# Two-layer hybrid block: row norms inside the attention, Silu written with Tanh, and the experts in seven passes

## The chip, the cores and the metric

One core of one Trainium2 chip runs the whole kernel. The metric is device time of one execution in microseconds; the lower, the better. Engines are named as the profile does: PE is TensorE, DVE is VectorE, ACT is ScalarE, POOL is GpSimd, SP is SyncE, which issues the loads.

## The reference

Two layers on one sequence of 256 tokens, model width 1024, everything float32. Each layer has a mixer of three branches (a gated linear recurrence, sparse attention with compressed, selected and window parts, a gated convolution), each with a row norm of its own, and then a mixture of 16 experts, of which each token takes two:

```python
for l in range(DEPTH):                                   # 2 layers
    mod = silu(c) @ ada_w[l] + ada_b[l]                  # six vectors: shifts, scales, gates
    h = rmsnorm(x, norm1_g[l]) * (1.0 + sc1) + sh1
    p = h @ w_in[l]                                      # split into the branches' inputs
    y = concat([rmsnorm(y_lru), rmsnorm(y_att), rmsnorm(y_cnv)])   # y_cnv = silu(layernorm(conv(.)))
    x = x + g1 * (y @ w_out[l])
    h2 = rmsnorm(x, norm2_g[l]) * (1.0 + sc2) + sh2
    # one group of four by argmax, two of its four experts by top_k, softmax weights
    x = x + g2 * sum_e comb[e] * (silu(h2 @ w_gate[e]) * (h2 @ w_up[e])) @ w_down[e]
```

An expert has three matrices of 1024 x 512, 2 MB each: 6.3 MB, 201 MB for the 32 experts of both layers. With these inputs the tokens of the 14 experts that are sorted (numbers 2 to 15) are, largest first, 47, 47, 46, 42, 39, 35, 25, 25, 23, 23, 22, 21, 17, 16 in layer 0 and 69, 56, 47, 38, 34, 30, 29, 23, 23, 22, 22, 21, 19, 18 in layer 1; experts 0 and 1 have 51 and 33, and 28 and 33.

## The kernel before

Weights come through a ring of six slots of 2 MB in SBUF. SP issues all loads in the order of the program (`load`, line 1779, for what stands ahead of the experts, `load_expert`, line 1784, for the experts, two 1 MB transfers for an item), and each load first waits for the last product that read its slot. So the ring runs ahead of PE by at most six items.

Ahead of the attention PE makes the projections, the recurrence's and the convolution's products and the compressed keys and values. ACT computes Tanh, Gelu, the recurrence's root, Silu of the convolution (1109, from its layer norm `cacc`) and the two row roots (1113, 1115, from row sums that PE makes with ones, 476). Each change of function on ACT loads a table (ACT_TABLE_LOAD). DVE computes the scan, the value blocks `vblk` (1590, the compressed values spread by head), the recurrence's row norm (1595, 1597) into `yT`, and then enters the attention. The attention is a software pipeline of ten steps over two token tiles and four head pairs: on PE, step i makes scores (509), a part of the modulation of later stages (439, in eight steps of layer 0 and in four of layer 1), the turned weights of step i-1 (521) and the values of step i-2 (534); at the start of a token tile come the compressed scores (500). On DVE, step i makes maxima (1303) and copies (1332); after step 2 it calls `between`, the convolution's row norm (`conv_rows`, 1603, 1605).

The experts run in passes. A pass has 128 token rows in four quads of 32; a quad is one expert's or a part of one. PE's matmuls have 32 rows each, one per quad, so a pass has the same products for any split. Before there are eight passes of two experts: pass 0 takes experts 0 and 1, whose weights are loaded ahead of the routing; pass i from 1 on takes rank i-1 and rank 14-i in the order of token numbers, with 96 and 32 rows in passes 1 to 4 and 64 and 64 in 5 to 7. A pass has six items in the ring, g0 g1 u0 u1 d0 d1 (gate, up, down, each in two halves of the contraction). On PE a pass is: gate product (615), scatter of the pass before (656, its results back to token rows), selection (586, 590), up product (615), gathering of the next pass's rows (568), transpose (627), columns (579), down product (639). In the last three passes scatter and selection stand ahead of the gate product. Ahead of the last pass PE, ACT, DVE and SP read a flag: if an expert has more tokens than its rows (`cap`), `dense_pass` runs all 16 experts on all tokens.

Before the first pass DVE finds each token's experts, copies the gathered rows of pass 0 (1352), turns them (1208) and then ranks the experts (1663 to 1703). `order` (1703) is what SP waits for to know which expert to load from pass 1 on.

```python
def tiles(i):
    return (0, 0, 0, 1) if 1 <= i <= 4 else (0, 0, 1, 1)

for i in range(NPAIR):
    late = i >= NPAIR - 3
    if not late:
        up(l, i, "g")
    if i:
        scatter(l, i - 1)
```

Of the kernel before, what the change touches and what calls it, by code (L numbers as in the profile page):

```python
# [27 lines left out]
P = 128  # L28
# [17 lines left out]
NPAIR = NX // 2  # L46
# [11 lines left out]
def layout(fields):  # L58

    at, out = 0, {}  # L60
    for name, n in fields:
# [9 lines left out]
                        ("half", 4)])  # L71
# [7 lines left out]
def constants():  # L79
# [24 lines left out]
    for i in range(NPAIR):  # L104
        for e in range(2):
            cap[2 + (i - 1 if e == 0 else NS - i) if i else e] = width(i, e)
    put("cap", np.tile(cap, (P, 1)))
    half = [p // QUAD < 2, p // QUAD >= 2, p // QUAD < 3, p // QUAD >= 3]
# [29 lines left out]
def tiles(i):  # L138

    return (0, 0, 0, 1) if 1 <= i <= 4 else (0, 0, 1, 1)  # L140
# [43 lines left out]
ITEMS = [kind + str(2 * i + e) for i in range(NPAIR) for kind in "gud" for e in range(2)]  # L184
# [22 lines left out]
def build(nc, d, out):  # L207
# [4 lines left out]
    with ctx:  # L212
# [47 lines left out]
        lamb = sb("lamb", [P, L, 6])  # L260
        ltmp = sb("ltmp", [P, L, 12])
# [11 lines left out]
        wslot = sb("wslot", [P, 4])  # L273
# [19 lines left out]
        def pair_of(i, natural, ranked):  # L293

            if i == 0:
                return by_tile(natural)[:, :, 0:2]
            return by_tile(ranked)[:, :, i - 1:NS - i + 1:NS - 2 * i + 1]
# [7 lines left out]
        osum = arena[:, 2048:2560]  # L305
        scmp = hT[:, 4, 0:NH * NCMP]
# [74 lines left out]
        def _(pe):  # L381
# [97 lines left out]
            def compressed(l, t):  # L479

                b = act_job("ocmp", l, t)
                wait_drained("pcT", l, t)
                mm(b[:, :], pcT[0:NH * NCMP, :], vblk[:, :, :].rearrange("p a b -> p (a b)"),
                   start=True, stop=True).then_inc(q["act_full"], 1)

            def attention(l):
# [52 lines left out]

                for i in range(TT * NP + 2):  # L540
# [41 lines left out]
            def selection(l, i):  # L582
# [6 lines left out]
                for t in range(TT):  # L589
                    last = mm(b[:, TT * P:TT * P + 2], sel32[:, t, :], pair_of(i, "we", "wer")[:, t, :],  # L590
# [3 lines left out]
            def weights(l, i, kind, m):  # L594

                arrived(l, kind + str(2 * i + m))
                halves = slot_of(l, kind + str(2 * i + m))[:, :].rearrange("p (e n) -> p e n", e=2)
                return [halves[:, e, :] for e in tiles(i)]

            def half_used(l, i, kind, last):  # L600

                last.then_inc(q["half_done"], 1)
                used[l, kind + str(2 * i)] = ("half_done", n("half_done"))

            def up(l, i, kind):

                b = (act_job if kind == "g" else dve_job)(kind, l, i)
                for k in range(KD):
                    if k % 4 == 0:
                        w = weights(l, i, kind, k // 4)  # L610
                        if kind == "g":
                            wait_drained("gather", l, i, k // 4)
# [4 lines left out]
                    if k == 3:  # L617
                        half_used(l, i, kind, last)
                last.then_inc(q["act_full" if kind == "g" else "dve_full"], 1)
                used[l, kind + str(2 * i + 1)] = written[kind, l, i]  # L620
# [9 lines left out]
            def down(l, i):  # L630

                wait_drained("hidT", l, i)
                for m in range(2):
# [11 lines left out]
                    if m == 0:  # L645
                        half_used(l, i, "d", last)
                used[l, "d" + str(2 * i + 1)] = ("down_done", n.now("down_done"))

            def scatter(l, i):

                for h in range(2):
                    pe.wait_ge(q["ysl_ready"], n("ysl_ready"))
                    for t in range(TT):
                        b = dve_job("scatter", l, i, t, h)
                        for part in range(2):
                            last = mm(b[:, :], selT[i % 2][:, t, :], ysp[:, part, h * CH:(h + 1) * CH],  # L656
                                      start=(part == 0), stop=(part == 1))
                        last.then_inc(q["dve_full"], 1)
# [43 lines left out]
            for l in range(L):  # L702
# [99 lines left out]
                b = act_job("lru_rms", l)  # L802
                pe.wait_ge(q["lru_sq"], n("lru_sq"))
                sum_rows(b, thr, "act_full")
                b = dve_job("vblk", l)
                wait_drained("vcmp", l)
                rep = C("rep", NCMP).rearrange("p (a b) -> p a b", a=2)
                for h in range(NKV):
                    last = mm(b[0:NH * NCMP, 0:HD], rep[:, h, :], vcmp[:, h, :], start=(h == 0), stop=(h == NKV - 1))
                last.then_inc(q["dve_full"], 1)  # L810
                b = act_job("conv_rms", l)
                pe.wait_ge(q["conv_sq2"], n("conv_sq2"))
                sum_rows(b, csq, "act_full")
                wait_drained("kcmp", l)
                wait_drained("kcat", l, 1)
                wait_drained("vblk", l)
# [71 lines left out]
                for i in range(NPAIR):  # L888
                    if i == NPAIR - 1:
# [1030 lines left out]
```

## Time and profile before

| | us |
|---|---|
| median of 3 runs | 895.46 (895.11 to 899.37) |
| profiled execution | 895.9 |
| its span | 894.1 |
| PE busy | 811.3 (91%) |
| DVE busy | 391.7 (44%) |
| ACT busy | 233.9 (26%) |
| DMA, mean over the span | 328 GB/s, 293.54 MB |

The span is what the profile sees; 1.8 us of the profiled execution lie around it. Layer 0 runs to about 460 us, layer 1 from there. In each layer the attention stands at about 134 to 181 us (563 to 605 in layer 1), the experts at 231 to 460 (654 to 884). Times in the rows are us from the span's start. A view by window gives, for a stretch, each engine's busy time and number of instructions, the clock that PE was granted as a share of 2.4 GHz, the mean busy share of the 16 DMA engines and the bytes moved. The chain of waits names what the end depended on, piece by piece. A timeline's row has in brackets how long the engine had been idle, and what released it.

### The profile page before, as it was taken

How to read it: one execution, taken by the hardware profiler on the slowest of the kernel's cores; microseconds unless marked ns; L12 is line 12 of the kernel's file. 1: busy time of each engine (PE TensorE's matmuls, PEld its weight loads, DVE VectorE, ACT ScalarE, POOL GpSimd, SP SyncE). 2: the span in 40 equal slices, each digit the busy share in tenths (PEclk: the TensorE clock that was granted, in tenths of full speed). 3: DMA queues.
4: the chain of work that ended last, by engine and by line, in shares of the span. 5: the costliest groups of instructions: out<-in, count | busy, mean ns of one | idle time of the engine just before them, and what ended most of it. 6: DMA issues, size and time to landing. Idle time of an engine off the chain costs nothing.

```text
span 894.1 us, 14047 instructions
## 1 busy us (share of the span) xinstructions
PE 811.3 (91%) x5680; PEld 428.6 (48%) x5680; DVE 391.7 (44%) x1005; ACT 233.9 (26%) x525; POOL 0.5 (0%) x5
## 2 busy tenths in 40 slices
PE   3599999997999999999869999899799999999984
PEld 0387864654443443343338786474434344334331
DVE  0368456746532332331233846684653233333123
ACT  1431175604121110111031107570412111111103
POOL 0000000000000000000000000000000000000000
PEclk9899999999899999999999999899989999999998
DMA  8999569944499999999997755970449999999992
GB/s 330 387 384 327 188 230 388 402 205 188 158 421 420 421 421 420 420 420 420 418 388 260 263 188 172 392 285 1 188 191 421 421 420 421 420 421 420 420 395 75
DMA packets 77215, 293.54 MB, mean 328 GB/s; under 512 B 4308, under 2 KB 14676, under 8 KB 52568
## 3 DMA queue, kind: packets, MB, share of 16 engines
q1 hardware_dynamic: 76992, 292.01, 82.9%
q8 instruction: 49, 0.80, 0.4%
q10 hardware_dynamic: 152, 0.54, 0.2%
q14 instruction: 22, 0.18, 0.1%
HBM read 291.49 MB, written 1.05 MB: 327 GB/s over the span
## 4 chain that ended last, share of the span: by engine, by line
PE 82%; ACT 6%; DVE 5%; SPq 3%; issue 2%; DMA 2%; DVEq 0%; ACTq 0%
PE bank L615 25%; PE bank L639 13%; PE bank L393 13%; PE bank L835 6%; PE bank L568 4%; PE bank L656 4%; PE bank L439 3%; PE bank L534 2%; PE bank L579 2%; PE bank L403 2%; DMA ring<-w_in_in 2%; PE bank L509 2%; SPq L1779 1%; PE bank L521 1%; PE bank L627 1%
## 5 line engine op out<-in xcount | busy, mean ns | idle before, releaser
L615 PE MATMUL bank<-ring,arena 128*32 128x512 f32 x2048 | 226.0, 595 | 1.9 <-DVE arena L1208 1.9
L615 PEld LDWEIGHTS bank<-ring,arena 128*32 128x32 f32 x2048 | 65.3, 110 | 145.5 <-issue 145.3
L393 PE MATMUL bank<-hT,ring 128*128 128x256 f32 x512 | 113.1, 380 | 1.9 <-DMA ring<-w_in_in 1.6
L639 PE MATMUL bank<-ring,hidT 128*32 128x512 f32 x1024 | 113.2, 594 | 1.4 <-ACT hidT L1012 1.4
L393 PEld LDWEIGHTS bank<-hT,ring 128*128 128x128 f32 x512 | 96.8, 190 | 20.3 <-issue 5.7
L439 PE MATMUL bank<-ring,scz 128*32 128x512 f32 x384 | 54.1, 687 | 20.8 <-DMA ring<-ada_w_in 20.8
L1376 DVE TENSOR_TENSOR arena<-bank,arena 128x512 f32<-128x512 f32 x16 | 11.1, 692 | 135.1 <-issue 85.8
L639 PEld LDWEIGHTS bank<-ring,hidT 128*32 128x32 f32 x1024 | 31.6, 110 | 70.5 <-issue 67.0
L1382 DVE SCALAR_TENSOR_TENSOR raw<-bank,wslot,grow 128x512 f32<-128x512 f32 x32 | 24.0, 751 | 90.9 <-PE bank L639 90.9
L1398 DVE TENSOR_TENSOR x<-bank,x 128x512 f32<-128x512 f32 x64 | 40.2, 685 | 50.1 <-PE bank L656 49.8
L835 PE MATMUL bank<-ring,yT 128*128 128x512 f32 x128 | 56.0, 593 | 0.0
L656 PE MATMUL bank<-ysp,selT 128*128 128x512 f32 x128 | 38.6, 446 | 17.4 <-DVE ysp L1389 8.8
L1509 DVE SCALAR_TENSOR_TENSOR cacc<-vp,param,cacc 128x256 f32<-128x256 f32 x120 | 47.9, 482 | 0.1
L984 ACT ACTIVATE xn<-bank 128x512 f32<-128x512 f32 x16 | 9.6, 597 | 135.0 <-PE bank L568 135.0
L998 ACT ACTIVATE ysp<-raw 128x512 fp32r<-128x512 f32 x32 | 20.2, 630 | 94.3 <-DVE raw L1382 94.3
L656 PEld LDWEIGHTS bank<-ysp,selT 128*128 128x128 f32 x128 | 23.8, 205 | 39.0 <-issue 17.0
L1006 ACT ACTIVATE arena<-bank 128x512 f32<-128x512 f32 x16 | 9.6, 597 | 122.9 <-PE bank L615 122.9
L835 PEld LDWEIGHTS bank<-ring,yT 128*128 128x128 f32 x128 | 23.9, 190 | 27.7 <-issue 27.7
L439 PEld LDWEIGHTS bank<-ring,scz 128*32 128x32 f32 x384 | 11.7, 118 | 50.9 <-issue 37.6
L1126 ACT ACTIVATE xn<-xn,mx 128x128 f32<-128x128 f32 (+1 forms) x64 | 28.5, 445 | 24.7 <-DVE mx L1208 24.7
L990 ACT ACTIVATE arena<-bank,cols,amul 128x128 f32<-128x128 f32 x64 | 24.0, 456 | 20.5 <-PE bank L579 20.5
L1208 DVE TENSOR_SCALAR arena<-bank,amul,cols 128x128 f32<-128x128 f32 x64 | 21.9, 405 | 13.3 <-PE bank L579 13.3
(249 smaller groups left out, 859.5 us busy)
## 6 DMA issues: line engine op xcount, KB each, us to landing
ring<-moe_w_gate_in SPq DMA_DIRECT2D x64, 1024.0 KB, 16.0
ring<-moe_w_up_in SPq DMA_DIRECT2D x64, 1024.0 KB, 17.2
ring<-moe_w_down_in SPq DMA_DIRECT2D x64, 1024.0 KB, 15.0
ring<-ada_w_in SPq DMA_DIRECT2D x24, 2048.0 KB, 15.3
ring<-w_in_in SPq DMA_DIRECT2D x8, 2048.0 KB, 18.6
ring<-w_out_in SPq DMA_DIRECT2D x4, 2048.0 KB, 20.6
ring<-cmp_k_w_in SPq DMA_DIRECT2D x2, 2048.0 KB, 15.6
ring<-cmp_v_w_in SPq DMA_DIRECT2D x2, 2048.0 KB, 11.1
```

Source lines behind the costliest of these rows:

```text
L393: last = mm(b[:, at + i * S:at + (i + 1) * S], w[:, k, c0 + i * P:c0 + (i + 1) * P], hT[:, k, :], start=(k == 0), stop=(k == KD - 1))
L439: last = mm(b[o:o + 32, :], scz[:, k, :], w[:, k, :], start=(k < 4), stop=(k >= 4))
L568: last = mm(b[:, :], sel[:, t, :], part[:, t, h * CH:(h + 1) * CH], start=(part is xnh and t == 0), stop=(part is xnl and t == TT - 1))
L615: last = mm(b[o:o + QUAD, :], xg[:, k, o:o + QUAD], w[j][:, (k % 4) * CH:(k % 4 + 1) * CH], start=(k == 0), stop=(k == KD - 1))
L639: last = mm(opsum[h][o:o + QUAD, :], hidT[i % 2][:, at:at + QUAD], w[c][:, j * D + h * CH:j * D + (h + 1) * CH], start=(m == 0 and j == 0) ...
L656: last = mm(b[:, :], selT[i % 2][:, t, :], ysp[:, part, h * CH:(h + 1) * CH], start=(part == 0), stop=(part == 1))
L835: last = mm(out[h, t][:, :], yT[:, k, t * P:(t + 1) * P], w[:, k, :], start=(k == 0), stop=(k == 5))
L990: last = A(xg[:, k, :], b[:, (k - 4) * P:(k - 3) * P], ACT.Identity, bias=cols[:, 2, k:k + 1], scale=amul[:, 1, k:k + 1])
L1126: last = A(seg, seg, ACT.Exp, bias=mx[:, h, 2 + ty:3 + ty], accum_out=sums[:, t, 1 + ty, h:h + 1])
L1382: step(V.scalar_tensor_tensor(ys[:, h * CH:(h + 1) * CH], opsum[h][:, :], wslot[:, 2:3], grow[:, h * CH:(h + 1) * CH], ALU.mult, ALU.mult) ...
L1398: step(V.tensor_tensor(dst, b[:, :], dst, ALU.add), "dve_free")
L1509: step(V.scalar_tensor_tensor(cacc[:, ct, :], vp[:, ct, j:j + S], cw[:, ct, j:j + 1], cacc[:, ct, :], ALU.mult, ALU.add), "conv_sum" if j ...
```

## The change

Four things, in the same kernel.

- **Seven passes.** A table `PASSES` gives for each pass the expert of each quad and the ranks. Pass 1 takes four experts (ranks 7 to 10) with 32 rows each and twelve items; passes 2 to 4 take two with 96 and 32 rows (ranks 0 and 13, 1 and 12, 2 and 11); passes 5 and 6 two with 64 (3 and 4, 5 and 6). Pass 0 is as before. A layer's items stay 48 and keep their order by pass, now gate, up, down, each by half and then by pair of experts.
- **Order within a pass.** `up` and `scatter` work by halves; every pass runs gate half 0, scatter half 0, gate half 1, scatter half 1, selection, up halves.
- **Ranking ahead of the gathered rows** on DVE.
- **Attention.** Silu(v) becomes (tanh(v/2) + 1) v/2: DVE scales the layer norm's result by half the gain and adds half the bias, ACT computes Tanh behind the gates' Tanh, DVE combines. The row sums (`row_sums`) and the value blocks' products (`value_blocks`) move into the attention on PE; on DVE the value blocks come after step 1, the recurrence's row norm after step 2, the convolution's after step 3.

```diff
+PASSES = (((0, 0, 1, 1), None), ((0, 1, 2, 3), (7, 8, 9, 10)), ((0, 0, 0, 1), (0, 13)), ((0, 0, 0, 1), (1, 12)),
+          ((0, 0, 0, 1), (2, 11)), ((0, 0, 1, 1), (3, 4)), ((0, 0, 1, 1), (5, 6)))
+NPASS = len(PASSES)
...
-    return (0, 0, 0, 1) if 1 <= i <= 4 else (0, 0, 1, 1)
+    return PASSES[i][0]
...
+                row_sums()
                 for i in range(TT * NP + 2):
...
+                    if i == 1:
+                        value_blocks()
...
             def weights(l, i, kind, m):
...
+                halves = []
+                for g in range(experts(i) // 2):
+                    arrived(l, (kind, i, m, g))
+                    slot = slot_of(l, (kind, i, m, g))[:, :].rearrange("p (e n) -> p e n", e=2)
+                    halves += [slot[:, 0, :], slot[:, 1, :]]
+                return [halves[e] for e in tiles(i)]
...
-                    late = i >= NPAIR - 3
-                    if not late:
-                        up(l, i, "g")
+                    up(l, i, "g", 0)
                     if i:
-                        scatter(l, i - 1)
+                        scatter(l, i - 1, 0)
+                    up(l, i, "g", 1)
+                    if i:
+                        scatter(l, i - 1, 1)
                     selection(l, i)
-                    if late:
-                        up(l, i, "g")
-                    up(l, i, "u")
+                    for m in range(2):
+                        up(l, i, "u", m)
...
+                act.wait_ge(q["conv_ln"], n("conv_ln"))
+                A(csq, cacc[:, :, :], ACT.Tanh).then_inc(q["conv_silu"], 1)
                 modulation(l, 3, 0)
...
-                act.wait_ge(q["conv_ln"], n("conv_ln"))
-                for ct in range(2):
-                    last = A(cacc[:, ct, :], cacc[:, ct, :], ACT.Silu, bias=W(l, "lnb")[:, ct:ct + 1],
-                             scale=W(l, "lng")[:, ct:ct + 1])
...
+                for ct in range(2):
+                    do(ts(cacc[:, ct, :], cacc[:, ct, :], lnh[:, ct:ct + 1], lnh[:, 2 + ct:3 + ct], ALU.mult, ALU.add),
+                       "conv_ln" if ct else "dve_steps")
...
+                wait("conv_silu")
+                do(V.scalar_tensor_tensor(cacc[:, :, :], csq, 1.0, cacc[:, :, :], ALU.add, ALU.mult))
+                do(V.tensor_tensor(csq2, cacc[:, :, :], cacc[:, :, :], ALU.mult), "conv_sq2")
...
-                attention(l, between=conv_rows)
+                attention(l, {1: value_blocks, 2: lru_rows, 3: conv_rows})
...
+                ranking(field("n")[:, 2:NX].unsqueeze(1), 1, NS, "lowr", "sgt", "sge", field("at").unsqueeze(1))
...
+                do(V.tensor_copy(order[:, :], field("id")[0:1, :]), "order")
                 gather_rows(l, 0)
                 if l < L - 1:
                     mod_cols(l + 1, 1)
                 gather_columns(l, 0)
-
-                ranking(field("n")[:, 2:NX].unsqueeze(1), 1, NS, "lowr", "sgt", "sge", field("at").unsqueeze(1))
...
-                do(V.tensor_copy(order[:, :], field("id")[0:1, :]), "order")
```

PE in pass 2 of layer 0, around the gate product (`ring` are the slots, `ysp` the results of the pass before). Before:

```order
L615 MATMUL bank0<-ring1,arena 32x512 x16
L615 MATMUL bank0<-ring2,arena 32x512 x16
L656 MATMUL bank4<-ysp,selT1 128x512 x2
L656 MATMUL bank5<-ysp,selT1 128x512 x2
L656 MATMUL bank3<-ysp,selT1 128x512 x2
```

And after:

```order
L655 MATMUL bank0<-ring1,arena 32x512 x16
L698 MATMUL bank4<-ysp,selT1 128x512 x2
L698 MATMUL bank5<-ysp,selT1 128x512 x2
L655 MATMUL bank0<-ring2,arena 32x512 x16
L698 MATMUL bank3<-ysp,selT1 128x512 x2
```

The scatter's first half now stands between the halves of the gate product.

DVE at the routing of layer 0 (`acc` holds the ranking's fields, `xn` the gathered rows). Before:

```order
L1685 COPY acc<-bank 128x16
L1352 COPY xn<-bank 128x512
L1216 TENSOR_REDUCE cols<-bank 128x4 x2
L1219 TENSOR_TENSOR cols<-cols,param 128x8
L1208 TENSOR_SCALAR arena<-bank,amul,cols 128x128 x4
L1663 TENSOR_TENSOR acc<-acc 128x196
```

And after:

```order
L1723 COPY acc<-bank 128x16
L1701 TENSOR_TENSOR acc<-acc 128x196
L1702 TENSOR_TENSOR acc<-acc 128x196
L1703 TENSOR_TENSOR acc<-acc,const 128x196
L1705 TENSOR_TENSOR acc<-acc 128x196
L1706 TENSOR_REDUCE acc<-acc 128x14
L1726 TENSOR_TENSOR acc<-acc,const 128x196
L1732 TENSOR_TENSOR acc<-acc,const 128x196
L1733 TENSOR_REDUCE acc<-acc 128x14
L1736 CAST order<-acc 1x14
L1379 COPY xn<-bank 128x512
```

The whole ranking up to `order` stands ahead of the copy of the gathered rows.

DVE in the attention, around the convolution's row norm (`mx` are row maxima, `hT` holds the compressed scores). Before, within the first token tile:

```order
L1332 COPY arena<-bank 128x256
L1603 RECIPROCAL yT<-yT 128x256
L1605 SCALAR_TENSOR_TENSOR yT<-cacc,param,yT 128x256 x2
L1303 ISA xn,mx<-bank,const 128x128
L1303 ISA mx 128x1
```

And after:

```order
L1235 TENSOR_SCALAR mx<-mx 128x2
L1359 COPY arena<-bank 128x256
L1641 RECIPROCAL yT<-yT 128x256
L1643 SCALAR_TENSOR_TENSOR yT<-cacc,param,yT 128x256 x2
L1314 TENSOR_TENSOR hT<-bank,const 128x4x15 x2
L1317 TENSOR_REDUCE cmx<-hT 128x8
L1318 TENSOR_TENSOR hT<-hT,cmx 128x120
```

The convolution's row norm now stands a step later, directly ahead of the second token tile's compressed scores.

## Rows read from the trace of the kernel before

**Rows 1.** By window: stretch, length, busy time by engine, clock, DMA share, GB/s.

```profile
290.00:320.00 30.00, 29.64 (x248) 11.88 (x241) 8.93 (x19) 4.98 (x10) 0.00 (x0) 1.00 1.02 421
...
138.00:140.00 2.00, 2.00 (x14) 0.46 (x16) 1.36 (x10) 1.16 (x6) 0.00 (x0) 0.50 1.04 382
```

**Rows 2.** Chain of waits in pass 2 of layer 0: start us, us, what.

```profile
284.93 6.87 PE bank L615 x64
...
301.62 2.06 PE bank L568 x8
...
305.64 7.00 PE bank L639 x64
```

**Rows 3.** Expert loads (line 1784): second up item, next-to-last pass, layers 0 and 1.

```profile
L1784 SPq DMA_DIRECT2D ring<-moe_w_up_in x2: 332/358/384, 386.4 to 386.8; - x2
...
DMA to landing us min/median/max: 20.4/21.9/23.4
...
L1784 SPq DMA_DIRECT2D ring<-moe_w_up_in x2: 332/358/383, 810.1 to 810.6; - x2
...
DMA to landing us min/median/max: 19.7/21.2/22.8
```

**Rows 4.** Chain of waits: first gate products, next-to-last down products, scatter behind the branch.

```profile
231.37 7.07 PE bank L615 x64
...
419.60 7.05 PE bank L639 x64
...
430.93 3.66 PE bank L656 x8
...
654.08 8.12 PE bank L615 x64
...
843.36 7.05 PE bank L639 x64
```

**Rows 5.** Timeline of DVE at the routing of layer 0: start us, us, what.

```profile
227.33 0.69 DVE L1352 COPY xn<-bank 128x512 f32<-128x512 f32 x1 [3.88 <-PE bank L568]
...
234.17 0.16 DVE L1703 CAST order<-acc 1x14 int32<-1x14 f32 x1
```

**Rows 6.** Timeline of SP: the first loads behind the ranking, layers 0 and 1.

```profile
235.89 3.58 SPq L1784 DMA_DIRECT2D ring<-moe_w_gate_in  x4
...
658.99 4.26 SPq L1784 DMA_DIRECT2D ring<-moe_w_gate_in  x4
```

**Rows 7.** Timeline of PE at the start of layer 0's attention.

```profile
134.11 1.53 PE L500 MATMUL bank<-kcmp,raw 64*128 64x15 f32 x16
137.22 1.08 PE L509 MATMUL bank<-kcat,raw 64*128 64x256 f32 x4 [1.58 <-DVE hT L1287]
138.23 3.19 PE L439 MATMUL bank<-ring,scz 128*32 128x512 f32 x16
...
141.98 1.92 PE L439 MATMUL bank<-ring,scz 128*32 128x512 f32 x16
```

**Rows 8.** Timeline of PE: scatter at the start of a late pass.

```profile
398.81 2.25 PE L656 MATMUL bank<-ysp,selT 128*128 128x512 f32 x8 [1.47 <-DVE ysp L1389]
```

**Rows 9.** Chain of waits ahead of layer 0's attention: Silu's table load and Silu.

```profile
129.74 1.28 ACT L1109
131.04 1.09 ACT cacc L1109 x2
```

**Rows 10.** Timeline of DVE ahead of and within the attention, layers 0 and 1.

```profile
128.86 0.69 DVE L1580 TENSOR_TENSOR xn<-xn 128x512 f32<-128x512 f32 x1
...
148.29 1.75 DVE L1603 RECIPROCAL yT<-yT 128x256 f32<-128x256 f32 x1
150.08 1.01 DVE L1605 SCALAR_TENSOR_TENSOR yT<-cacc,param,yT 128x256 f32<-128x256 f32 x2
...
154.44 0.22 DVE L1287 TENSOR_TENSOR hT<-bank,const 128x60 f32<-128x60 f32 x1 [1.39 <-PE bank L500]
...
582.80 0.22 DVE L1287 TENSOR_TENSOR hT<-bank,const 128x60 f32<-128x60 f32 x1 [0.30 <-PE bank L500]
```

More of the change, by code:

```diff
@@ L183 @@
 CMP = ("cmpk", "cmpv")
-ITEMS = [kind + str(2 * i + e) for i in range(NPAIR) for kind in "gud" for e in range(2)]
+PARTS = [[(kind, i, m, g) for kind in "gud" for m in range(2) for g in range(experts(i) // 2)] for i in range(NPASS)]
+ITEMS = [item for part in PARTS for item in part]
 BEFORE = [sum(len(HEADS[i]) + len(ITEMS) for i in range(l)) for l in range(L)]
@@ L594, in weights, with half_used, up @@
             def weights(l, i, kind, m):
[L596 to L612, printed above, removed]
+                halves = []
[4 more added lines that the diff above has]
+                return [halves[e] for e in tiles(i)]
+            def half_used(l, i, kind, m, mark):
+                for g in range(experts(i) // 2):
+                    used[l, (kind, i, m, g)] = mark
+            def up(l, i, kind, m):
+                if m == 0:
+                    (act_job if kind == "g" else dve_job)(kind, l, i)
+                b = bank_of[kind, l, i]
+                w = weights(l, i, kind, m)
+                if kind == "g":
+                    wait_drained("gather", l, i, m)
+                for k in range(4 * m, 4 * m + 4):
                     for j in range(4):
@@ L645, in down, with scatter @@
                     if m == 0:
[L646 to L658, printed above, removed]
+                        last.then_inc(q["half_done"], 1)
+                        half_used(l, i, "d", 0, ("half_done", n("half_done")))
+                half_used(l, i, "d", 1, ("down_done", n.now("down_done")))
+            def scatter(l, i, h):
+                pe.wait_ge(q["ysl_ready"], n("ysl_ready"))
+                for t in range(TT):
+                    b = dve_job("scatter", l, i, t, h)
+                    for part in range(2):
+                        last = mm(b[:, :], selT[i % 2][:, t, :], ysp[:, part, h * CH:(h + 1) * CH],
+                                  start=(part == 0), stop=(part == 1))
+                    last.then_inc(q["dve_full"], 1)
             def dense_pass(l):
@@ L887, in _ @@
                 gather_columns(l, 0)
[L888 to L889 removed]
+                for i in range(NPASS):
+                    if i == NPASS - 1:
                         pe.wait_ge(q["routed"], l + 1)
@@ L963, in scattered @@
             def scattered(l):
-                return {(h, t): drained["scatter", l, NPAIR - 1, t, h] for h in range(2) for t in range(TT)}
+                return {(h, t): drained["scatter", l, NPASS - 1, t, h] for h in range(2) for t in range(TT)}
             def projected():
@@ L1341, in select_tokens @@
                 lo = 0
-                for e in range(2):
+                for e in range(experts(i)):
                     w = width(i, e)
```

174 lines of the change are left out of this document (94 added, 80 removed).

## The prediction

> **What bounds the kernel now.** I read the busy shares in 40 slices first, then the chain of work that ended last, then stretches of it as tables by window and the timelines of single engines.
>
> The middle of each layer's experts is a stretch in which two resources are full at once: from 290 to 320 us TensorE is busy 29.64 of 30 us at full clock and the DMA engines move 421 GB/s at a share of 1.02 [rows 1]. So both prices of a pass matter. On TensorE a pass runs from one gate product to the next: 284.93 to 305.64 + 7.00 = 312.64, 27.7 us [rows 2]. On the DMA side it is six items of 2 MB: at 421 GB/s one item is 2.097 MB / 421 = 5.0 us and six are 30 us. TensorE is the faster one. It starts with a lead of loads to catch up with (the first loads wait for the ranking and the first free slot), so it meets the loads only late. In layer 0 the second up item of the next-to-last pass is issued at 386.4 to 386.8 and lands up to 23.4 us later, at 410.2 [rows 3]; its product ends 4.0 us ahead of the down product at 419.60, at 415.6 [rows 2, 4], and a half product is 3.5, so it began at 412.1. Only 1.9 us lie between landing and use. TensorE ends that pass at 419.60 + 7.05 = 426.65 and layer 1's at 843.36 + 7.05 = 850.41 [rows 4]. These two times are what the expert part of the change can move.
>
> Ahead of the attention the chain alternates between ScalarE and VectorE, and TensorE waits 1.58 us for its first scores [rows 7]. That is the other place.
>
> **The change part by part.**
>
> *Seven passes.* What goes is one TensorE pass, 27.7 us a layer. What doesn't go is weights: 16 experts are 48 items before and after, and 42 items follow pass 0. Pass 1 now has twelve of them, 60 us of loads, on the same 27.7 us of products; TensorE waits there, and from there on each pass has 30 us of loads on 27.7 us of work. So its end is set by landings. Item number 41 (of 0 to 47), the second up item of the next-to-last pass, is the same number in both kernels. By the saturated DMA it lands where it does now, less what the first issue gains (next step). Behind it in the pass stand half a product (3.5), the gather, transpose and columns (305.64 - 301.62 = 4.0) and the down product (7.0): 14.5 us [rows 2]. Down items follow at 5 and 10 us, under those 14.5. The slots don't starve the queue: a slot's load waits for the product six items before it, and with TensorE waiting for landings that product ends some 3.5 us after its own landing, while five further items (25 us) are queued. The tightest slot is that of pass 0's first down item: by the products of [rows 2], freed at about 253.6, when four items of pass 1 have been issued from 234.9 on and the fourth lands at about 257; 3 us are left.
>
> *Ranking ahead of the gathered rows.* VectorE idles 3.88 us ahead of the rows' copy, and the ranking that now ends at 234.17 + 0.16 = 234.33 starts after that copy [rows 5]. Moved into the idle time it is eight operations of about 0.4, 3.2 us, and hides; the cast comes at about 226.7. But the first load needs the slot of the gate product's first half as well: it starts at 231.37 and is free at 231.37 + 3.5 = 234.9 [rows 4]. The first issue goes from 235.89 [rows 6] to 234.9: 1.0 us, not 7.6. In layer 1 the gate product starts at 654.08 at a lower clock and takes 8.12 us [rows 4]; its first half takes the 8.12 less 3.5, free at 658.7 against an issue at 658.99 [rows 6]: 0.3 us.
>
> Sum of the two: layer 0 410.2 - 1.0 + 14.5 = 423.7 against 426.65, **-2.9**. Layer 1: the item of 810.1 to 810.6 lands 22.8 us later, at 833.4 [rows 3]; 833.4 - 0.3 + 14.5 = 847.6 against 850.41, **-2.8**. Together -5.7. The last pass keeps its branch, its products and its 4.3 us of standing TensorE (426.65 to 430.93 [rows 4]) and is taken as equal: its final down item comes 30 us after item 41, ahead of its use.
>
> Bounds: at best the landing gains nothing more and TensorE keeps up exactly, -6; at worst TensorE arrives late by what waits at a low clock cost it (a rival below).
>
> *Scatter between the halves of the gate product.* All passes now run g half, scatter, g half, scatter. The same eight products; the half g (3.5) covers VectorE's and ScalarE's writing of the scattered rows. Now in the late passes TensorE idles 1.47 us for them [rows 8]; that goes, but lies under the landings. Nothing.
>
> *Silu by Tanh.* Silu's own table load of 1.28 and its two operations of 1.09 leave ScalarE's chain ahead of the attention [rows 9]. One Tanh of 128x512 comes in behind the gates' Tanh, without a load of its own; I take 0.6 (two halves took 1.09). It waits for the layer norm, and the modulation's copy and the recurrence's root queue behind it; VectorE does that norm, with two more scalings, ahead of its own wait for ScalarE, so that wait costs nothing, and if it did it would be those two, some 0.9. The Trainium skill (ScalarE: Activation LUTs, What ACT_TABLE_LOAD costs) puts a switch at about 2.7 us with its drain; the row has 1.28 and the next operation 0.02 behind it, so that I don't use the page's figure. By it the sum would be some 2.8 us lower for two layers.
>
> VectorE pays for it ahead of the recurrence: one combining operation and the convolution's square, both 128x512, 0.7 each by the row at 128.86 [rows 10]. The recurrence's square, done at 128.86 + 0.69 = 129.55 now, comes at 131.0. Then on TensorE come two row sums, each taken as the four 128x256 products at 137.22, 1.08, to 133.2, and the compressed scores of 1.53 [rows 7], to 134.7. The first scores now begin at 137.22 since VectorE is in the recurrence's reciprocal and products until then; these move behind the second step of the attention. **So the first scores come at 134.7, 2.5 us earlier.** The 1.58 us of standing TensorE go. Behind them the modulation takes 3.19 with 0.50 of the clock granted from 138 to 140, and the next one 1.92 [rows 1, 7]: 1.3 more, and by the same ratio 0.4 of the scores' 1.08. I take that gain too, 1.7: -4.2 in all.
>
> Given back: the value blocks' products come into the attention, 0.5. The row norms (1.75 + 1.01 = 2.76 on VectorE [rows 10]) each come a step later, the convolution's after step 3, just ahead of the second token tile. In layer 0 VectorE idled 1.39 there [rows 10], and of the other 1.4 a modulation on TensorE (1.92 [rows 7]) covers some; I take half, 0.7, as lost: -4.2 + 0.5 + 0.7 = **-3.0**. In layer 1 VectorE idled 0.30 [rows 10], so 2.5 are new, and no modulation stands at that step: 1.5 lost (the scores that follow hide the rest), and 1.0 for a low clock behind TensorE's new wait: -4.2 + 0.5 + 1.5 + 1.0 = **-1.2**. Sum -4.2. Bounds for a layer: -4.2 (nothing given back) to -1.0 in layer 0 (all of the 2.76 on the path) and +0.8 in layer 1 (the same without a clock gain).
>
> **Sum.** -5.7 - 4.2 = -9.9. The profiled execution has 895.9 (span 894.1 and 1.8 around it): 886.0. The median is 0.44 below that execution, so 885.6.
>
> **The rivals.**
>
> *TensorE lags behind the loads* (0.18). It waits about 6 us in pass 1 and 1 to 2 us several times in each later pass. After the 4.3 us at the branch the eight scatter products took 3.66 us [rows 4], where after 1.47 us of waiting in a busy stretch they took 2.25 [rows 8]. So long waits cost about 1.4 and short ones nothing, which speaks against a lag; for it, after 1.58 us ahead of the attention the clock did fall [rows 1, 7]. If every up item in the late passes ran at half clock, the half product takes 7.0 for 3.5 and the end comes up to 3 us later in each layer: the expert gain is gone, 885.6 + 6 = 891.6. The Trainium skill (TensorE: Matmul & The Clock Gate, HAM oscillation) tells of a matmul loop that waits for its loads and begins each burst cold; it speaks for this rival, the row at 398.81 against it.
>
> *The attention gives it all back* (0.15). If VectorE is the later engine over the steps with the row norms, the attention's end doesn't move: 895.46 - 5.7 = 889.8.
>
> *A pass less is a pass less* (0.02). If the loads were not the limit, 27.7 x 2 would go: 895.46 - 4.2 - 55.4 = 835.9. It needs loads faster than the 421 GB/s of [rows 1] at a share of 1.02.
>
> *Slower: a token list that is too long* (0.02). Ranks 7 to 10 now have 32 slots each instead of 96 or 64. By the reference's routing they have 25 tokens at most in layer 0 and 23 in layer 1, so it holds. One expert with 33 decides: then the dense pass runs, with 16 experts of 6.3 MB at 421 GB/s, 239 us a layer: over 1120. Another 0.02 stand for a slower kernel of another cause.
>
> **How the numbers follow.** The forecast has 0.61. The range goes from 881 (both layers at the better bound of the attention) to 891.5, which takes in the attention's rival and about half of the lag; below and above lie the rest. About 0.5%, 4.5 us, is what a measurement of this kernel can tell from no change, so that the border is at 891.0. Faster: the forecast, the naive pass, most of the attention's rival and half of the lag, 0.85. Same: the rest of these, 0.11. Slower 0.04.
>
> **What would show it.** The down product of the next-to-last pass ends at about 423.7 less the attention's 3.0 in layer 0, since the start of the experts shifts with it; item 41 lands about 14.5 ahead of it. TensorE waits for the loads of pass 1, and the DMA share stays at 1.0 until the last pass. The first scores come 2.5 us earlier and no stretch at 0.50 follows them. Wrong would be: a gap in the DMA share in passes 1 and 2 (slots), the late passes with products of 7 us a half (lag), or an attention whose first scores gain and whose output products don't.

## The result, and the profile after

| | median us (runs) | ratio to before, 95% interval |
|---|---|---|
| before, in the same sittings | 900.5 (12) | 1 |
| changed kernel | 895.21 (12) | 0.9949 (0.993 to 0.9968) |
| forecast | 885.6 | 0.989, as 886.0 / 895.9 |

The kernel before took 900.5 us when it was run again beside the changed one, 5 us more than the median of three that the prediction started from; the ratio is what counts. It says 0.5% faster, 4.6 us of 900.5 (2.9 to 6.3), where 9.9 were forecast: the sign is right, the size twice too large, and 895.21 lies above the range of 881 to 891.5. A part of that is the start: the upper end of the range is 4.0 us below the 895.46 that it was worked out from, and the measured gain is 4.6.

The page of the changed kernel (its profiled execution took 896.36 us, with a span of 894.6) shows first that the limit has moved. The busy line, and the shares of the chain that ended last by engine:

```profile
PE 780.6 (87%) x5228; PEld 412.0 (46%) x5228; DVE 378.4 (42%) x981; ACT 221.0 (25%) x503; POOL 0.5 (0%) x5
...
PE 57%; DMA 29%; ACT 5%; DVE 5%; issue 2%; SPq 2%; DVEq 0%; ACTq 0%
```

TensorE is busy for 30.7 us less. The two passes that went were 55.4; an expert product now takes 625 and 622 ns in the mean (gate and up, down) against 595 and 594 before, as many of them now run at the lower clock. The chain goes through DMA for 29% of the span, against 2% before. To see where a stage gains or loses, I measure three stages between marks that both kernels have: the attention, from the 64 products of 128x256 ahead of it to the first output product; the passes, from the first gate product to the end of the next-to-last pass's down product; the last pass, from there to the end of its down product. In microseconds, layer 0 / layer 1, of one execution each:

| | attention | passes | last pass |
|---|---|---|---|
| before | 61.2 / 56.2 | 195.2 / 196.3 | 32.0 / 31.7 |
| before, second trace | 61.2 / 56.2 | 195.2 / 198.0 | 31.9 / 34.1 |
| changed | 60.9 / 56.4 | 192.5 / 194.6 | 35.3 / 32.2 |
| changed, second trace | 61.9 / 56.3 | 192.5 / 194.8 | 32.2 / 35.5 |
| forecast, changed less before | -3.0 / -1.2 | -2.9 / -2.8 | 0 / 0 |

Against the first trace of before, the passes gain about what was forecast in layer 0 and 1.7 in layer 1. The attention gains nothing. The last pass is 1.4 to 3.8 us longer in one layer or the other, depending on the traces compared.

**The experts.** TensorE's timeline in the changed kernel, layer 0 (start us, us, engine, line and operation; in brackets how long the engine had been idle, and for what):

```profile
269.29 5.34 PE L655 MATMUL bank<-ring,arena 128*32 128x512 f32 x32 [1.69 <-DMA ring<-moe_w_up_in]
279.21 5.94 PE L655 MATMUL bank<-ring,arena 128*32 128x512 f32 x32 [4.58 <-DMA ring<-moe_w_up_in]
...
299.08 6.24 PE L681 MATMUL bank<-ring,hidT 128*32 128x512 f32 x32 [6.30 <-DMA ring<-moe_w_down_in]
...
409.76 3.64 PE L655 MATMUL bank<-ring,arena 128*32 128x512 f32 x32 [1.04 <-DMA ring<-moe_w_up_in]
...
417.37 7.07 PE L681 MATMUL bank<-ring,hidT 128*32 128x512 f32 x64
428.91 6.18 PE L655 MATMUL bank<-ring,arena 128*32 128x512 f32 x32 [4.46 <-issue]
```

The first three rows are pass 1, where TensorE waits for the twelve items (1.7, 4.6 and 6.3 us) and goes on at the lower clock (from 279.2 to 283.9 us the granted clock is 0.50): half a product takes 5.3 to 6.2 us for 3.64. By pass 5 nothing is left of that: its second up half waits 1.04 us for its load, runs at full clock, and the down product starts at 417.37 and ends at 424.4. The row of 428.91 is the last pass behind its branch. The load itself, as in [rows 3], and the first issue, as in [rows 6]:

```profile
L1821 SPq DMA_DIRECT2D ring<-moe_w_up_in x2: 333/358/384, 382.9 to 383.4; - x2
...
DMA to landing us min/median/max: 23.9/25.1/26.4
```

```profile
235.80 12.01 SPq L1821 DMA_DIRECT2D ring<-moe_w_gate_in  x8
...
661.27 8.55 SPq L1821 DMA_DIRECT2D ring<-moe_w_gate_in  x6
```

The second transfer, issued at 383.4, lands 26.4 us later, at about 409.7. In layer 0 the first gate product starts at 231.95, so item 41 lands 177.8 us behind it, against 410.2 - 231.37 = 178.8 before [rows 3, 4]: the 1.0 us that was forecast. The ranking has gone where it was meant to, ahead of the copy that [rows 5] had first:

```profile
228.08 0.16 DVE L1736 CAST order<-acc 1x14 int32<-1x14 f32 x1
228.72 0.69 DVE L1379 COPY xn<-bank 128x512 f32<-128x512 f32 x1 [0.48 <-PE bank L604]
```

The list of experts is ready at 228.2, the first issue comes at 235.80, with the slot.

**The attention.** TensorE's timeline at its entrance in layer 0, as in [rows 7], and at the second token tile:

```profile
121.32 3.66 PE L815 MATMUL bank<-ring,arena 128*32 128x256 f32 x64 [0.18 <-issue]
...
134.26 1.53 PE L514 MATMUL bank<-kcmp,raw 64*128 64x15 f32 x16
135.80 0.70 PE L523 MATMUL bank<-kcat,raw 64*128 64x256 f32 x4
136.44 1.92 PE L451 MATMUL bank<-ring,scz 128*32 128x512 f32 x16
138.29 0.70 PE L523 MATMUL bank<-kcat,raw 64*128 64x256 f32 x4
...
150.90 1.53 PE L514 MATMUL bank<-kcmp,raw 64*128 64x15 f32 x16
153.91 1.85 PE L523 MATMUL bank<-kcat,raw 64*128 64x512 f32 x4 [1.48 <-DVE hT L1314]
155.69 2.84 PE L451 MATMUL bank<-ring,scz 128*32 128x512 f32 x16
...
182.22 7.09 PE L864 MATMUL bank<-ring,yT 128*128 128x512 f32 x16
```

Read from the 64 products on, the first scores come at 135.80 - 121.32 = 14.5 us. The rows of the kernel before that answer to the first line and to the second scores are

```profile
120.24 3.66 PE L773 MATMUL bank<-ring,arena 128*32 128x256 f32 x64 [0.18 <-issue]
...
141.34 0.70 PE L509 MATMUL bank<-kcat,raw 64*128 64x256 f32 x4
```

and the first scores came at 137.22 - 120.24 = 17.0 [rows 7]: 2.5 earlier now, as forecast. The second scores come 138.29 - 121.32 = 17.0 us behind the mark; before, they came 141.34 - 120.24 = 21.1 behind it: 4.1 earlier, where 4.2 were forecast. Then the second tile's scores wait 1.48 us, and they and the modulation behind them run slower (1.85 and 2.84; in the step after, 1.13 and 1.92). At the output product 0.3 us are left. The chain of waits shows who is late:

```profile
145.47 0.43 DVE arena L1359
...
145.93 1.76 DVE arena L1633
...
147.71 0.50 DVE yT L1635
...
150.25 0.44 DVE arena L1359
...
150.71 1.76 DVE yT L1641
...
152.50 0.50 DVE yT L1643
...
153.54 0.23 DVE hT L1314
...
153.91 1.85 PE bank L523 x4
```

L1633 and L1635 are the recurrence's row norm, L1641 and L1643 the convolution's. From 145.4 to 153.8 the chain is VectorE and nothing else: two row norms of 2.76 us in two steps, one behind the other. Before, one row norm stood in the first of these two places (at 148.29 [rows 10]), and VectorE idled 1.39 us behind it; the other is new. In layer 1 the wait is longer and the clock behind it lower (timeline, and the view by window with the clock as the third number from the end):

```profile
582.39 2.08 PE L523 MATMUL bank<-kcat,raw 64*128 64x512 f32 x4 [2.78 <-DVE hT L1314]
```

```profile
582.40:586.40 4.00, 4.00 (x13) 2.22 (x14) 2.39 (x13) 1.13 (x4) 0.00 (x0) 0.50 1.01 422
```

### The profile page after: what moved, and what is told of

Same layout as the page of the kernel before. It is cut to its first block, busy times and chain, and to the rows that moved or that the text cites. A ratio compares the mean times of both kernels' runs of the same rounds, so it can differ in the third digit from the quotient of the medians.

```text
span 894.6 us, 13077 instructions
## 1 busy us (share of the span) xinstructions
PE 780.6 (87%) x5228; PEld 412.0 (46%) x5228; DVE 378.4 (42%) x981; ACT 221.0 (25%) x503; POOL 0.5 (0%) x5
## 4 chain that ended last, share of the span: by engine, by line
PE 57%; DMA 29%; ACT 5%; DVE 5%; issue 2%; SPq 2%; DVEq 0%; ACTq 0%
DMA ring<-moe_w_up_in 21%; PE bank L405 13%; PE bank L655 12%; PE bank L864 6%; DMA ring<-moe_w_gate_in 6%; PE bank L681 6%; PE bank L451 3%; DMA ring<-ada_w_in 3%; PE bank L604 2%; PE bank L548 2%; PE bank L415 2%; PE bank L523 2%; PE bank L535 1%; PE bank L461 1%; PE bank L480 1%
## 5 line engine op out<-in xcount | busy, mean ns | idle before, releaser
L655 PE MATMUL bank<-ring,arena 128*32 128x512 f32 x1792 | 214.8, 625 | 38.8 <-DMA ring<-moe_w_up_in 22.2
L655 PEld LDWEIGHTS bank<-ring,arena 128*32 128x32 f32 x1792 | 59.2, 114 | 173.9 <-issue 151.0
L681 PE MATMUL bank<-ring,hidT 128*32 128x512 f32 x896 | 105.1, 622 | 13.6 <-DMA ring<-moe_w_down_in 12.2
L1425 DVE TENSOR_TENSOR x<-bank,x 128x512 f32<-128x512 f32 x56 | 35.9, 686 | 83.8 <-PE bank L698 83.8
L681 PEld LDWEIGHTS bank<-ring,hidT 128*32 128x32 f32 x896 | 29.0, 114 | 78.8 <-issue 75.6
L1409 DVE SCALAR_TENSOR_TENSOR raw<-bank,wslot,grow 128x512 f32<-128x512 f32 x28 | 21.0, 752 | 98.5 <-PE bank L681 98.5
L1028 ACT ACTIVATE ysp<-raw 128x512 fp32r<-128x512 f32 x28 | 17.6, 630 | 101.2 <-DVE raw L1409 101.2
L864 PEld LDWEIGHTS bank<-ring,yT 128*128 128x128 f32 x128 | 23.9, 190 | 27.7 <-issue 27.7
L698 PE MATMUL bank<-ysp,selT 128*128 128x512 f32 x112 | 33.2, 421 | 2.9 <-DVE ysp L1416 2.9
L698 PEld LDWEIGHTS bank<-ysp,selT 128*128 128x128 f32 x112 | 18.9, 188 | 27.9 <-issue 20.1
L1020 ACT ACTIVATE arena<-bank,cols,amul 128x128 f32<-128x128 f32 x56 | 21.0, 456 | 17.2 <-PE bank L615 17.2
L1330 DVE CUSTOM_DVE_ANT_0 xn<-bank,const 128x128 f32<-128x128 f32 (+1 forms) x64 | 20.4, 355 | 11.1 <-PE bank L523 10.1
```

Of the source, the lines that this page charges most:

```text
L655: last = mm(b[o:o + QUAD, :], xg[:, k, o:o + QUAD], w[j][:, (k % 4) * CH:(k % 4 + 1) * CH], start=(k == 0), stop=(k == KD - 1))
L681: last = mm(opsum[h][o:o + QUAD, :], hidT[i % 2][:, at:at + QUAD], w[c][:, j * D + h * CH:j * D + (h + 1) * CH], start=(m == 0 and j == 0) ...
L864: last = mm(out[h, t][:, :], yT[:, k, t * P:(t + 1) * P], w[:, k, :], start=(k == 0), stop=(k == 5))
L1020: last = A(xg[:, k, :], b[:, (k - 4) * P:(k - 3) * P], ACT.Identity, bias=cols[:, 2, k:k + 1], scale=amul[:, 1, k:k + 1])
L1330: step(V.tensor_tensor_reduce(out=sp[j % 4][:, ty * S:ty * S + w], in0=b[:, ty * S:ty * S + w], in1=C("causal")[:, 2 * P - w:2 * P], scale ...
L1409: step(V.scalar_tensor_tensor(ys[:, h * CH:(h + 1) * CH], opsum[h][:, :], wslot[:, 4:5], grow[:, h * CH:(h + 1) * CH], ALU.mult, ALU.mult) ...
```

## The experiments

The theory that they test: the passes carry the whole gain, and the attention's gain at the entrance is given back at the second token tile, by the second row norm on VectorE and the clock behind TensorE's wait. The rival: the attention carries the gain, and the passes give theirs back in the last pass.

**1. The kernel before, once more.** No edit.

> The kernel before, unchanged, for a trace of a second execution. Theory A (the profiled execution of before was one of its shorter ones): its span is 3 to 8 us above 894.1, and the extra time is products at the lower clock behind waits, at the branch ahead of the last pass and at the start of the layers. Theory B (executions differ by their loads): the landings of the second up items move, the products keep their durations.

900.52 us (ratio 1.0004, 0.9985 to 1.0023), span 897.5, 3.4 above the first trace. The attention took the same 61.2 and 56.2. What is longer is layer 1's passes, by 1.7, where the first gate product took 9.81 us instead of 8.12, and its last pass, by 2.4, where the down product took 8.77 us instead of 7.07. So most of the 3.4 us between these two executions of one kernel are products at the lower clock; theory A.

**2. The passes alone.** The kernel before with every part of the change that is not the attention or Silu:

```diff
+PASSES = (((0, 0, 1, 1), None), ((0, 1, 2, 3), (7, 8, 9, 10)), ...
+                    up(l, i, "g", 0)
+                        scatter(l, i - 1, 0)
...
+                in_order(C("expert"), field("id"))
+                do(V.tensor_copy(order[:, :], field("id")[0:1, :]), "order")
                 gather_rows(l, 0)
```

> Seven passes, the new order within a pass and the ranking ahead of the gathered rows; the attention and Silu as before. Theory A (the next-to-last pass ends 2 to 3 us earlier in each layer, and a gate product at the lower clock behind the branch takes it back): 0 to 3 us faster than before. Theory B (the passes carry the measured 4.5 us, the attention nothing): 4 to 5 us faster.

895.36 us, ratio 0.9946 (0.9927 to 0.9966): 4.9 us faster, as much as the whole change. Passes of 192.6 and 194.6 us, last passes of 32.8 and 32.2. Theory B on this point. The last pass is 0.8 and 0.5 us longer than in the first trace of before, and 0.9 longer and 1.9 shorter than in the second. The seven passes, the order within a pass and the ranking went in together; how the 4.9 divide between them no run shows.

**3. The attention alone.** The kernel before with the other part:

```diff
-                attention(l, between=conv_rows)
+                attention(l, {1: value_blocks, 2: lru_rows, 3: conv_rows})
...
+                A(csq, cacc[:, :, :], ACT.Tanh).then_inc(q["conv_silu"], 1)
```

> Silu by Tanh and the row norms in the attention; eight passes as before. Theory A (4.2 us gained at the first scores of each layer, nearly all of it lost at the second token tile, where TensorE waits for the convolution's row norm and goes on at the lower clock): within 1.5 us of before. Theory B (the attention carries the gain): 3 to 5 us faster.

898.57 us, ratio 0.9992 (0.9972 to 1.0011): no difference that can be measured (-0.7 us, between -2.5 and +1.0). Its trace parts the wait from the clock. In layer 0 the wait is there and the clock stays up:

```profile
152.54 1.13 PE L514 MATMUL bank<-kcat,raw 64*128 64x512 f32 x4 [1.47 <-DVE hT L1298]
153.60 1.92 PE L442 MATMUL bank<-ring,scz 128*32 128x512 f32 x16
```

Here the attention of layer 0 took 59.3 us, 2.0 less than before; in the two traces of the changed kernel, with the same wait and the lower clock, 60.9 and 61.9. So at this place the clock is worth 1.6 to 2.6 us; the value blocks' products and the wait alone leave 2.0 of the 4.1. The attention's code is the same in both kernels, so the clock may differ between executions here; no two traces of one kernel show it at this place. In layer 1, with a wait of 2.78, the attention took 56.4.

**4. The convolution's row norm later.** The changed kernel with

```diff
-                attention(l, {1: value_blocks, 2: lru_rows, 3: conv_rows})
+                attention(l, {1: value_blocks, 2: lru_rows, 5: conv_root, 7: conv_rows})
```

where `conv_root` is its reciprocal and `conv_rows` its two products.

> The changed kernel, with the convolution's row norm taken away from step 3: its reciprocal after step 5, its two products after step 7. Theory A: TensorE no longer waits 1.5 and 2.8 us for the second tile's scores and keeps full clock; the output products come 3 to 4 us earlier in each layer, so 6 to 8 us less than the changed kernel. Theory B (VectorE is the limit all through the attention, the wait only moves): within 1.5 us of the changed kernel.

890.32 us, ratio 0.9900 (0.9876 to 0.9925), 4.9 less than the changed kernel. The attention took 58.2 and 54.0 us, 3.0 and 2.2 less than before. TensorE's timeline at the second tile in layer 0, and the wait that is left in layer 1:

```profile
150.15 1.53 PE L514 MATMUL bank<-kcmp,raw 64*128 64x15 f32 x16
151.69 1.13 PE L523 MATMUL bank<-kcat,raw 64*128 64x512 f32 x4
152.75 1.92 PE L451 MATMUL bank<-ring,scz 128*32 128x512 f32 x16
...
586.40 0.66 PE L548 MATMUL bank<-vslc,arena 128*128 128x64 f32 x4 [1.21 <-DVE arena L1288]
```

No wait and full clock at the second tile. In layer 1 the reciprocal behind step 5 makes step 6 late by 1.21 us, a part of why 4.9 came and not 6 to 8. Theory A, with a smaller size.

**5. Branch and row norm moved.** Experiment 4, and the flag read ahead of pass 2 instead of the last pass, on all four engines:

```diff
-                    if i == NPASS - 1:
+                    if i == FLAG:          # FLAG = 2
                         pe.wait_ge(q["routed"], l + 1)
```

> The changed kernel with the convolution's row norm late (as in conv_late) and the reading of the flag with its branch moved from ahead of the last pass to ahead of pass 2. Theory A (TensorE has slack against the loads in passes 2 to 5, none of it is left behind the branch in the last pass): the 4.3 us of standing TensorE and the low clock behind it go under the loads, the last pass is bound by its own landings: 4 to 5 us a layer, 8 to 10 less than conv_late. Theory B (the loads end so late that the last pass has to wait for them anyway): within 2 us of conv_late.

883.24 us, ratio 0.9816 (0.9784 to 0.9849), 7.1 below experiment 4 and the fastest kernel of all. TensorE's timeline behind the branch's new place, and in the last pass of layer 0:

```profile
305.11 3.64 PE L656 MATMUL bank<-ring,arena 128*32 128x512 f32 x32 [3.09 <-issue]
...
422.44 3.64 PE L656 MATMUL bank<-ring,arena 128*32 128x512 f32 x32 [0.78 <-issue]
...
437.28 3.64 PE L656 MATMUL bank<-ring,arena 128*32 128x512 f32 x32 [1.02 <-DMA ring<-moe_w_up_in]
...
443.40 8.77 PE L682 MATMUL bank<-ring,hidT 128*32 128x512 f32 x64 [0.69 <-ACT hidT L1043]
```

The branch's 3 us stand where TensorE would wait for loads in the passes after it anyway: the passes take 192.4 and 194.6 us, against 192.3 and 192.8 in experiment 4 and 192.5 and 194.6 in the changed kernel. The last pass takes 30.5 and 28.7 us, against 33.3 and 34.9 in experiment 4, and in layer 0 now waits for its own second up item. Theory A, a little below its range.

**6. Scatter first in the last pass.**

```diff
+                    late = i == NPASS - 1
+                    if not late:
+                        up(l, i, "g", 0)
...
                     selection(l, i)
+                    if late:
+                        up(l, i, "g", 0)
+                        up(l, i, "g", 1)
```

> The changed kernel, but in the last pass scatter and selection stand ahead of the gate product again, so that the low clock behind the branch falls on the eight scatter products. Theory A (the gate product pays more for the low clock, 2.6 and 1.4 us in the profiled execution, than the scatter, 1.5 and 1.3): 1 to 2 us less than the changed kernel. Theory B (the low clock costs the same stretch of time whatever stands in it): within 1 us of it.

894.24 us, ratio 0.9938 (0.9914 to 0.9962), the changed kernel's within the intervals. Last passes of 34.5 and 33.1 us. Which products stand behind the branch makes no difference that I can measure: theory B.

**7 and 8. Half the bytes of every expert load.** Before and changed; half of every slot keeps old contents, so the results are not the reference's, and the flag's bound is raised, so that the dense pass is never called:

```diff
-                src = EX[kind][bass.ds(expert + l * NX, 1), :, lo:hi]
-                sync.dma_start(dst, src.rearrange("a p n -> p (a n)")).then_inc(sem, 16)
+                mid = (lo + hi) // 2
+                src = EX[kind][bass.ds(expert + l * NX, 1), :, lo:mid]
+                sync.dma_start(dst[:, 0:mid - lo], src.rearrange("a p n -> p (a n)")).then_inc(sem, 16)
```

> The kernel before with half the bytes of every expert load (each transfer brings the first half of its columns, the rest of the slot keeps old contents; the flag's bound is raised so that the routing can't call the dense pass): eight passes, loads no limit. Both theories: TensorE is nearly never late against the loads before, so 0 to 8 us below the kernel before.

> The changed kernel with half the bytes of every expert load, in the same way. Theory A (the loads of 42 items set the end of the seven passes): with the loads away a pass less is worth its products, 27.7 us a layer: 50 to 56 us below half_before. Theory B (TensorE's own work in the seven passes, with new waits and low clock, eats the pass): within 15 us of half_before.

895.8 us (ratio 0.9966, 0.9941 to 0.9991) and 837.58 us (0.9312, 0.9275 to 0.935). The kernel before gains 3 us from lighter loads, the changed one 57.6 us. The same window in both, first before, then changed:

```profile
265.00:395.00 130.00, 126.74 (x1048) 51.84 (x1050) 40.94 (x91) 20.92 (x42) 0.00 (x0) 1.00 0.64 220
```

```profile
265.00:395.00 130.00, 128.21 (x1058) 52.48 (x1054) 41.02 (x89) 21.51 (x43) 0.00 (x0) 1.00 0.73 272
```

With the DMA engines at 0.64 and 0.73, the changed kernel is 58.2 us faster than the one before, against 27.7 x 2 = 55.4 of products in the two passes that went; what the other 2.8 are is not shown. So the changed kernel has had the pass removed in full; its loads hide it. The time is a little above theory A's 50 to 56 and far from theory B's 15.

**9. Tanh with the row norms where they were.** The changed kernel with

```diff
-                attention(l, {1: value_blocks, 2: lru_rows, 3: conv_rows})
+                value_blocks()
+                lru_rows()
+                attention(l, {2: conv_rows})
```

> The changed kernel with Tanh, but with the value blocks and the recurrence's row norm ahead of the attention and the convolution's after step 2, as before. Theory A (what Tanh saves ahead of the attention is 1 to 2 us, most of the entrance's gain comes from taking the recurrence's norm out of the way; and the wait at the second tile is due to where the convolution's norm stands): first scores 0.5 to 1.5 us earlier than before, no new wait at the second tile; 0 to 2 us below the changed kernel. Theory B (Tanh alone brings the whole 2.5 us to the entrance): 4 to 6 us below the changed kernel.

897.98 us, ratio 0.9974 (0.9956 to 0.9993), 2 us above the changed kernel in the same sitting (experiment 10), with intervals that overlap; neither theory's size. TensorE's timeline in layer 0:

```profile
136.69 1.12 PE L523 MATMUL bank<-kcat,raw 64*128 64x256 f32 x4 [2.56 <-DVE hT L1313]
137.74 3.15 PE L451 MATMUL bank<-ring,scz 128*32 128x512 f32 x16
...
154.27 1.13 PE L523 MATMUL bank<-kcat,raw 64*128 64x512 f32 x4
```

The second tile has no wait, as expected: one row norm a step ahead is covered. But the first scores come no earlier: 17.6 us behind the 64 products (at 119.09 here), against 17.0 before, and the attention takes 61.9 and 57.4 us, 0.7 and 1.2 more than before. One thing is not as it was in the kernel before: on TensorE the value blocks' products stand behind both row sums here, and stood ahead of the second one there. VectorE waits for them before it begins the recurrence's row norm:

```profile
132.77 0.69 DVE L1626 TENSOR_TENSOR vp<-bank,const 120x512 f32<-120x512 f32 x1 [1.91 <-PE bank L569]
```

ScalarE's root for that norm was done at 131.28 + 0.47 = 131.75, and the norm began at 133.50. Without this wait it could have begun up to 1.7 us earlier, an estimate from these rows, and the first scores with it. So the run shows that the entrance gains nothing in this order; it does not show that Silu by Tanh alone brings nothing, nor how the entrance's 2.5 us divide between Tanh and the moved norm.

**10. The changed kernel, once more.** No edit.

> The changed kernel, unchanged, for a trace of a second execution. Theory A: in the attention, from the 64 products of 128x256 ahead of it to the first output product, 59 to 61 us in layer 0 and 56 to 57 in layer 1 (before 61.2 and 56.2), depending on whether the clock falls behind the wait at the second tile; the seven passes 2 to 3 us shorter than before in each layer. Theory B (the profiled execution of the changed kernel was an odd one): the attention 3 us shorter in layer 0.

895.84 us, ratio 0.9954 (0.9933 to 0.9974). Attention 61.9 and 56.3, passes 192.5 and 194.8: theory A, in layer 0 a little longer than stated. The last pass was long in the other layer this time (32.2 / 35.5).

## Why the prediction was half right

**What bounds the experts: right.** Loads set the end of the seven passes, item 41 landed 1.0 us earlier relative to the first gate product in layer 0, and the next-to-last pass ended 14.7 us behind the landing (14.5 forecast). Experiments 7 and 8 show it from the other side. The passes' term was -5.7; alone they measured -4.9 (-3.1 to -6.6). Layer 1 fell short against the first trace of before: -1.7 where -2.8 was forecast. Its first gate product began at the lower clock,

```profile
655.72 8.77 PE L655 MATMUL bank<-ring,arena 128*32 128x512 f32 x64 [1.10 <-DVE arena L1235]
```

so its first slot came free late: the first issue lies 661.27 - 655.72 = 5.6 us behind it, against 658.99 - 654.08 = 4.9 before [rows 4, 6], and item 41 landed 179.9 us behind it, against 833.4 - 654.08 = 179.3. The forecast had taken 0.3 us of gain there. In experiment 4's trace, where the same product ran at full clock, layer 1's passes took 192.8. In the second trace of before this product took 9.81 us, and against that trace the layer's passes gain 3.2 to 3.4.

**The rival of a lagging TensorE: not seen.** It waited 6.3 us in pass 1 and fell to the lower clock, and had caught up by pass 5. The Trainium skill (TensorE: Matmul & The Clock Gate, HAM oscillation) describes bursts that start cold behind waits for loads; the trace agrees for the long waits (5.94 and 6.24 us for half a product) and not for the 1.04 us in pass 5, which was followed by 3.64.

**The attention's entrance: right in its size.** 2.5 us to the first scores and 4.1 to the second in layer 0, 2.5 and 4.7 in layer 1, in both kernels read from the same mark. How much of it is Tanh's and how much the moved norm's stays open (experiment 9).

**What the attention gives back: wrong, and this is the step that failed.** The prediction read: "In layer 0 VectorE idled 1.39 there [rows 10], and of the other 1.4 a modulation on TensorE (1.92 [rows 7]) covers some; I take half, 0.7, as lost", and 1.5 and 1.0 in layer 1. The idle times were read rightly. After step 2 there is a row norm in both kernels; the one after step 3 is new, and it is 2.76 - 1.39 = 1.4 us more than VectorE had free there in layer 0. What failed is the cover. TensorE's timeline has no modulation between the compressed scores (150.90) and the scores that wait (153.91), so nothing hid the 1.4: TensorE waited 1.48, where 0.7 was taken. In layer 1 the scores that follow hid nothing either: the wait is 2.78, where 1.5 was taken. And the clock behind the wait was put at nothing in layer 0, where it fell too.

Added up from the starts of the same products in both kernels: of the 4.1 us gained at the second scores of layer 0, about 0.7 went with the value blocks' products, 1.5 with the wait and 1.6 with the slow products behind it, and 0.3 were left. Of layer 1's 4.7, it was 0.4, 2.8 and 1.7, and the attention ended 0.2 later. So 3.8 and 4.9 us were given back, for 1.2 and 3.0 forecast; in the second trace of the changed kernel, 4.8 in layer 0, and 2.2 in experiment 3, where the clock stayed up. Experiment 3 shows no gain from the whole part as it stands, experiment 4 that moving the second norm away brings 4.9 us. This was the second rival, "the attention gives it all back". Its reason, VectorE being the later engine over those steps, covers the wait; the lower clock, which took 1.6 and 1.7 us, it did not name. It should have had more than 0.15.

**The last pass "taken as equal": open.** In the two traces of the changed kernel the last pass is 33.8 us in the mean, 32.4 in the two of before. Behind the branch half a gate product took 6.18 us in layer 0, where the scatter took 3.66 before [rows 4]. But experiment 6 puts the scatter back and gains nothing measurable, and the 8.77 us down product, which makes most of the difference between single passes, also shows up in the kernel before. Experiment 3's trace, which has the old order, has 33.3 and 33.4. Whether the new order costs something there is not settled.

**The sum.** -4.9 from the passes and -0.7 from the attention, which is not clear of nothing, is -5.6, against -4.6 (-2.9 to -6.3) measured.

## What to carry to other kernels

When work is added to an engine just ahead of the place where another engine waits for it, count all of it beyond the idle time that the old trace shows there, unless a row shows what covers the rest. Here 2.76 us of row norm on 1.39 us of idle time made a wait of 1.48, and on 0.30 us one of 2.78. Then give the clock behind the new wait a price of its own: here it cost 1.6 to 2.6 us in layer 0, as much as the wait or more.

When loads are the limit of a loop, removing compute moves the end only to the landings, but the slack that it leaves is real: here it was free room for a 4 us branch, worth 7 us in experiment 5, as in the last pass the branch had stood on TensorE's path with slow products behind it.

## What was not expected of the hardware

The granted clock behind a short wait is not the same from one trace to the next. At the second tile of layer 0 the same wait (1.47 or 1.48 us) was followed by scores of 1.13 us in experiment 3 and of 1.85 and 2.08 us in the two traces of the changed kernel. The last down product of layer 0, behind a wait of 0.69 us, took 8.77 us in one trace of the changed kernel and 7.07 in the other, and in layer 1 the other way round. So a single trace's row at such a place can be off by 1 to 2 us, and the spans of the two traces of the kernel before differ by 3.4 us, nearly as much as the change was worth.
